# TensorE's products without a reader left out of the router and of the step ahead of the first expert

### Which function is being tuned?

```python
g_sel = jnp.argmax(g_logit, axis=-1)                # one of 4 groups
top_v, top_i = lax.top_k(e_logit, MOE_TOP_K)        # 2 of the 8 experts in it
gate = jax.nn.softmax(top_v, axis=-1) * p_g[:, None]
expert = g_sel[:, None] * MOE_EXPERTS_PER_GROUP + top_i
...
def expert_block(args):
    xb, e = args
    return (jax.nn.silu(xb @ w_gate[e]) * (xb @ w_up[e])) @ w_down[e]
...
for layer in range(DEPTH):
    ...
    x = x + mix.astype(x.dtype)
    h = rms_norm(x, norm_ffn_g[layer])
    x = x + hier_moe(h, ...)
```

### What does the change do?

All calls of `pe_keep_busy`, and the function, are taken out: 6 products of 512 columns after the logits, 3 (512, 512, 256) after the counts, 4 (three of 512, one of 256) after the lists, and 1 of 512 between the transposes of the first expert and its gate and up products; in both layers. Nothing else is touched: no wait, load or buffer.

```diff
-        def pe_keep_busy(b, *widths):
-
-            for w in widths:
-                nc.tensor.matmul(bank[b][:, 0:w], ident, CT[:, P:P + w], start=True, stop=True)
-
@@ pe_router
             nc.tensor.matmul(bank[3][:, 0:NE], ONES[:, :], rt("S"), start=True, stop=True).then_inc(g_lgC.s, 1)
-            pe_keep_busy(6, 512, 512, 256)
 
             pe.wait_ge(g_exr.s, 4 * l + 3)
@@ pe_moe
-            pe_keep_busy(6, 512, 512, 512, 256)
             pe.wait_ge(xg_ld[0], 16 * (NE // 2) * l + 16)
             pe_x(0, e_xt)
-            pe_keep_busy(6, 512)
             step(0, 0, 0, first=True)
@@ pe_out (layer 0)
             pe_fold(pe, 0, 1)
-            pe_keep_busy(6, *([512] * 6))
```

### What does the profiler show before the change?

The page is one execution under the profiler, slowest core; times in us unless marked ns, Lnnn a source line. Parts: engine busy times, 40 slices in busy tenths (PEclk is TensorE's granted clock), DMA queues, the critical chain, the costliest instruction groups (busy, mean ns, idle before and its releaser), DMA issues. The chain is left out here.

```text
span 1536.6 us, 18999 instructions
## 1 busy us (share of the span) xinstructions
PE 1369.4 (89%) x7125; PEld 656.2 (43%) x7125; DVE 531.2 (35%) x1264; ACT 257.7 (17%) x546; POOL 197.0 (13%) x364
## 2 busy tenths in 40 slices
PE   6999998999997888888889999999998878887887
PEld 4454575444333333333336547864333323332332
DVE  6999987261111111111123156644111110101015
ACT  3211122221000000000012145441000000000002
POOL 5300000011221111111101000001112111111110
PEclk9999999999999999999999999999999999999998
DMA  8313534559999999999996110198999999999995
GB/s 250 131 55 86 73 124 192 220 214 418 425 426 424 428 427 425 427 428 425 426 417 237 55 55 1 33 400 333 425 424 426 427 426 426 427 426 427 427 426 238
DMA packets 75379, 479.46 MB, mean 312 GB/s; under 512 B 16472, under 2 KB 23384, under 8 KB 49712
## 3 DMA queue, kind: packets, MB, share of 16 engines
q1 hardware_dynamic: 62672, 454.36, 72.7%
q0 software_dynamic: 11216, 19.28, 3.6%
q10 hardware_dynamic: 1424, 4.89, 0.8%
HBM read 468.02 MB, written 26.74 MB: 322 GB/s over the span
## 5 line engine op out<-in xcount | busy, mean ns | idle before, releaser
L812 PE MATMUL psum<-ring,work 128*64 128x512 f32 x704 | 331.8, 627 | 49.7 <-DMA ring<-in_moe_w_up 49.7
L813 PE MATMUL psum<-ring,work 128*64 128x512 f32 x704 | 332.2, 628 | 0.0
L1012 DVE TENSOR_TENSOR work<-work,psum 64x512 f32<-64x512 f32 x64 | 44.2, 690 | 543.3 <-ACT work L970 543.2
L812 PEld LDWEIGHTS psum<-ring,work 128*64 128x64 f32 x704 | 98.5, 144 | 259.6 <-issue 228.7
L827 PE MATMUL psum<-ring,work 128*64 128x512 f32 x704 | 160.7, 598 | 29.8 <-DVE work L1015 29.6
L812 PE MATMUL psum<-work 128*64 128x512 f32 x320 | 152.4, 632 | 27.1 <-DMA work<-in_moe_w_up 27.1
L970 ACT ACTIVATE work<-psum 64x512 f32<-64x512 f32 x64 | 37.8, 590 | 794.8 <-PE psum L813 794.8
L813 PE MATMUL psum<-work 128*64 128x512 f32 x320 | 152.7, 634 | 0.0
L1018 DVE COPY work<-psum 128x512 f32<-128x512 f32 x60 | 41.5, 692 | 229.7 <-PE psum L827 229.7
L1947 PE MATMUL psum<-ring,hT 128*128 128x512 f32 x256 | 113.6, 600 | 0.0
L813 PEld LDWEIGHTS psum<-ring,work 128*64 128x64 f32 x704 | 98.6, 144 | 2.0
(11 more groups left out here) (409 smaller groups left out, 1600.4 us busy)
## 6 DMA issues: line engine op xcount, KB each, us to landing
ring<-in_moe_w_down SPq DMA_DIRECT2D x44, 2048.0 KB, 36.6
ring<-in_moe_w_gate SPq DMA_DIRECT2D x40, 2048.0 KB, 32.2
ring<-in_moe_w_up SPq DMA_DIRECT2D x40, 2048.0 KB, 36.7
work<-in_moe_w_gate SPq DMA_DIRECT2D x20, 2048.0 KB, 32.1
hT<-in_moe_w_down SPq DMA_DIRECT2D x20, 2048.0 KB, 36.5
work<-in_moe_w_up SPq DMA_DIRECT2D x20, 2048.0 KB, 36.5
ring<-in_hyb_w_in SPq DMA_DIRECT2D x5, 2048.0 KB, 8.5
ring<-in_moe_w_gate SPq DMA_DIRECT2D x8, 1024.0 KB, 7.5
```

The lines of the kernel that those rows point to most:

```text
L812: nc.tensor.matmul(bank[2 + b][0:BLK, :], x, g[:, c, :], start=c == 0, stop=c == KC - 1)
L813: i = nc.tensor.matmul(bank[2 + b][BLK:P, :], x, u[:, c, :], start=c == 0, stop=c == KC - 1)
L1012: nc.vector.tensor_tensor(HD[b], AA[b], bank[2 + b][BLK:P, :], ALU.mult).then_inc(done, 1)
```

### What were the times without the change?

| | before |
|---|---|
| time, median of 3 | 1540.18 us (1539.28 to 1541.35) |
| profiled execution: time, span | 1538.41 us, 1536.6 us |
| TensorE matmuls busy | 1369.4 us (89%) |
| VectorE, ScalarE, GpSimd busy | 531.2, 257.7, 197.0 us |
| DMA moved | 479.46 MB, mean 312 GB/s |
| granted TensorE clock, mean | 0.975 |
| products without a reader (L527) | 56 records, median 592 ns, from 323.1 to 1051.5 us |
| DMA share, 360 to 780 us and 1060 to 1500 us | 1.00 to 1.02 in every 20 us |

### What was expected?

The prediction took the path to run over VectorE's small operations, gather, transposes and expert 0's first products, then full DMA engines. Losses of 3.4 us (layer 0) and 2.3 us (layer 1) sum to 5.7 us: 1545.8 us, range 1541.2 to 1550.5.

### Did it help?

Change in run time: +0.3%.

With the products taken out the kernel takes 1546.24 us (median of 5 executions, 1541.28 to 1548.11) against 1540.18 us before (1539.28 to 1541.35). The ratio is 1.003, 95% interval 1.0018 to 1.0041: slower by 2.8 to 6.3 us. The profiled execution took 1543.39 us.

The account below looks back on a forecast made before the run.

Parts of the forecast that it names:

- The removal gains nothing by itself.: Router to expert 0's first products: no removed product delays the path, so taking them out gains about 0 us.
- The clock falls in the router and comes back in expert 0.: TensorE, with nothing to do from 323.1 us until near 329.6 us, drops its clock in the router, regaining it inside expert 0.
- Layer 0: lists 1.1, transposes 0.5, first gate and up products 1.8 us more, 3.4 in sum.: Layer 0's router and expert 0: extra time of these products at the lower clock, 3.4 us in all.
- Layer 1: 2.3 us, as the wait for the store of h hides the lists.: Layer 1's router: GpSimd waits for the store of h instead of the lists, hiding the list term and leaving 2.3 us.
- A late first reload shifts all that follows.: Expert loop: DMA engines have no slack (share 1.01), so a later first reload shifts later transfers; the 5.7 us reaches the end.

### Why was the prediction right, and where a size was off?

The kernel became slower, by 6.1 us of the medians (ratio 1.003, 1.0018 to 1.0041), where 5.6 us were forecast. The mechanism was the one forecast; that the two numbers lie so close is in part luck, as told below.

The main cause: without the products, TensorE idles for 6.30 us between the logits and the counts, its granted clock falls from 1.00 to 0.50 (2.4 to 1.2 GHz) and comes back only inside expert 0's first products. The weights' first reload, which waits for half of these products, is issued at 347.28 us instead of 343.80 us in layer 0 (3.25 us later, counted from the logits) and 1.55 us later in layer 1. In the expert loop behind it the DMA engines are full (share 1.00 to 1.02 in each 20 us from 360 to 780 us), and nothing was caught up: the experts' results of layer 0 were read back 4.46 us later. Two measurements show the two halves of it. With all products kept and four more put ahead of expert 0, the clock stayed at 1.00, the first reloads came 7.0 us later in all, and the kernel took 1548.01 against 1540.55 us: a late start of expert 0 and its reload costs about its length. With only the six products after the logits kept of the fourteen a layer, the clock fell to 0.50 after the counts, the list products took 1.92 us instead of 1.12, and the kernel took 1546.45 us: the loss returns with the clock.

The steps:

- *The removal gains nothing by itself.* Right but for about 0.1 us: the list products began 0.22 us later after the change, at a logits' end that was 0.23 us later; they wait for VectorE in both kernels. Only the product just ahead of expert 0 had been in the way: the first gate product began 0.17 us after the end of ScalarE's copy with it and 0.06 us without it.
- *The clock falls in the router and comes back in expert 0.* Right: 0.62 from 324 to 330 us, 0.50 from 330 to 342 us, 1.00 from 348 us on. The Trainium skill, "TensorE: Matmul & The Clock Gate", section "What's actually happening", says that the gate knows two rates only, half and full; the trace agrees: the records of expert 0's gate products follow each other every 0.85 us, and later every 0.43 us.
- *Layer 0: lists 1.1, transposes 0.5, first gate and up products 1.8 us more, 3.4 in sum.* The sum was 3.25 us, but the terms were off: 0.81 (1.12 to 1.93), 0.38 (0.75 to 1.13) and 2.27 us (from the first product to the reload 5.96 us for 3.69), with some 0.2 us of the first two not reaching the reload, half of it the 0.1 us just named. The first two had been priced 0.4 us too high and the last 0.5 us too low, so that the sum came out is luck. The last was priced from one stretch of the expert loop (480 to 500 us, clock 0.91), in which 3.6 of 20 us were spent at the lower level; here the clock stayed there for longer, until about 346 us, 4.6 us into the products (an estimate from the mean clock of 0.67 from 342 to 348 us).
- *Layer 1: 2.3 us, as the wait for the store of h hides the lists.* The hiding was right: GpSimd's first copy came no later after the logits than before (12.69 us against 12.92). The sum was mis-sized: 1.55 us. The first products lost 1.57 us instead of 1.8, and the transposes 0.38 us instead of 0.5. The 0.38 us did not show at the reload, as the gather came 0.28 us earlier after the logits and the product ahead of expert 0 was no longer in the way (0.1 us). The earlier gather is not due to the products missing in layer 1, so that this part is luck: where layer 1 had kept all of them and only layer 0 had lost them, its gather came 0.34 us earlier too.
- *A late first reload shifts all that follows.* Right within 1 us: the delay of 3.48 us at layer 0's reload was 4.46 us when the experts' results were read back, that of 5.62 us at layer 1's reload 4.88 us at the first store of the result.

So the two reloads account for 4.8 us. The profiled executions differ by 4.9 us (spans 1536.6 and 1541.5 us), and the means of the five executions each by 5.0 us (1540.3 and 1545.3 us). The 6.1 us of the medians is larger, and the five executions after range over 6.8 us, so the last 1.3 us is not explained by the trace and may be spread. Against the trace the forecast was some 0.8 us too high, nearly all of it in layer 1.

### What carries over to other kernels?

Work without a reader can be worth its keep where TensorE waits for other engines just ahead of a stretch on which transfers hang: price it not by its own time but by what the next products take at the lower clock and by what waits for them. With all the filling in place TensorE idled for at most 1.09 us at a time in the router, and the clock stayed at 1.00. Two ways of keeping it in part saved nothing. Where only the products next to expert 0 were kept, they began after the clock had fallen, ran at the lower level themselves and held up the transposes: the first reloads came 6.8 us later in all, against 4.8 us with none kept. The times point the same way (1548.31 and 1546.24 us), but the intervals of their ratios overlap. Ahead of a stretch bound by DMA, look for the instruction that lets the first transfer go; here a delay of 7.0 us there came back as 7.5 us at the end.

### What was unexpected?

- The clock fell with much less idle time than in the router without any products: with only the six after the logits kept, TensorE idled for 1.08 us, ran the two counts (0.41 and 0.39 us), idled for 2.54 us, and the list products after that were already at the lower level (0.84 mean from 330 to 336 us, then 0.50). The Trainium skill, "TensorE: Matmul & The Clock Gate", section "Why this matters for your kernels", advises against idle gaps between bursts of matmuls. The trace agrees for the gap of 6.30 us with all products out. With the six kept, the two gaps are each shorter than those that the page warns of, and the clock fell all the same.
- The four products after the lists took 3.27 us at the full clock, and 5.81 us in layer 0 and 4.64 us in layer 1 when they began at the lower level.
- Single executions of the unchanged kernel lay between 1535.94 and 1543.75 us, a wider range than the difference looked for; the timelines of single executions differ by up to 2.2 us already at the first logits (322.70 to 324.90 us), so the delays above are counted from there.
